# Expert rows weighted by slot and added in memory onto stored residual rows

## The chip, the cores and the metric

One core of one Trainium2 chip runs the whole kernel. The core has five engines that work side by side, each through its own list of instructions: TensorE (PE, with its weight loads as PEld), VectorE (DVE), ScalarE (ACT), GpSimd (POOL) and SyncE (SP). Sixteen DMA engines move data between HBM and the on-chip memory; SP issues plain transfers, POOL the indirect ones that gather or scatter rows by a list of row numbers. The metric is the device time of one execution in microseconds.

## The reference, cut to what matters

One inference step of a one-layer encoder over 1,024 prompt frames and 64 sample frames, 1,088 tokens of 1,024 float32 values. Attention and its residual come first and give `x`; the change is in what follows:

```python
h = rmsnorm(x, g_ffn_norm)
pg = softmax(h @ w_rg + b_rg)                # 4 groups, the best one is taken
g_idx, p_grp = argmax(pg), max(pg)
le = (h @ w_re + b_re)[group g_idx]          # 8 experts in that group
w_top, i_top = top_k(softmax(le), 2)
w_top = w_top / sum(w_top) * p_grp
# for the two experts e of a token:
hid = silu(h @ w_gate[e]) * (h @ w_up[e]) * weight
x = x + sum over both of hid @ w_down[e]     # 1024 -> 128 -> 1024
y = rmsnorm(x, g_final)
```

There are 32 experts in 4 groups; both experts of a token lie in one group.

## The kernel before, in words

The projection of the inputs fills 0 to 270 us, attention 270 to 483. From 484 to 633 us the output projection, the residual, the second norm and the router run, token tile by token tile (9 tiles of 128 tokens, the last of 64). The residual `x` stays on chip as `o_all`; the normed rows `h` go to a buffer in HBM, `h_rows`, by SP (`send_h`).

The router gives each token two experts and a rank within each, and so a slot in that expert's tile of 128 rows. One-hot matrices of slot and expert turn this into a table by matmuls (`place`, `table`, bank 4): for each expert and slot, the token's row in `h_rows` and, as a second column, its row in `y_rows`. `y_rows` has two rows for a token, one for each of its experts. Unused slots hold a number out of bounds, and their rows are skipped. Tokens that do not fit a tile go to a second loop, which here runs zero times.

Then comes the expert loop, 641 to 834.5 us, one expert at a time. Each engine has its own hand-written order:

- POOL copies the expert's row numbers to a small tile (L696), gathers its `h` rows (`gather`, L699), copies the second column (L708) and scatters finished rows (`scatter`, L713). It gathers five experts ahead; there are four buffers for each.
- PE does, for expert tt, gate and up of tt+1 (`gu`, L2030) with the transpose of hid of tt in the middle (`hd`, L2068), the transposes of the gathered rows of tt+2 (`tg`, L2021), and the down product of tt (`dn`, L2037 to L2039). The down product splits each operand in a high and a low part, hence six matmuls.
- ACT copies half of the transposed rows (`copy_gT`, L1028), half of the result (`copy_y`, L1051), forms exp(−gate) (`gate_exp`, L1034) and the high parts of hid (L1040) and of the down weights (`high_down`, L1045).
- DVE does the rest of the gate in four operations (`gate`, L1552 to L1558: plus one, reciprocal, two products), the other halves of the copies (L1547, L1564) and the low parts (L1569, L1574). In the first eight steps it also does what is left of the router's work (`count_over` to `weigh`).
- SP refills the weights. There are eight slots, each for the gate, up and down weights of one expert (3 x 512 KB); `refill` fetches gate and up (L530) as soon as an expert's gate product is done, down (L534) once its down product is done.

When the last scatter has landed, the end stage runs (840.5 to 885.8 us): SP loads, for each token tile, both rows of `y_rows` (`load_y`, L619 and L620), DVE weights each and adds it to `o_all` (`add_y`, L1620 and L1623), ACT squares and sums (`norm_f`, L1101) and takes the root (L1104), DVE inverts (L1628) and scales (L1630), SP stores (L624, the last L635).

Of the kernel before, what the change touches and what calls it, by code (L numbers as in the profile page):

```python
# [15 lines left out]
P = 128  # L16
# [29 lines left out]
def build(nc, t):  # L46

    ctx = ExitStack()
    with ctx:
# [64 lines left out]
        for name in ("e", "s", "r", "a", "hid", "hidT"):  # L114
            ex[name] = [cut(big, at + u * FE, FE) for u in range(2)]
            if name == "hidT":
                hid_h = [rounded(f"hid_h{u}", big_at, at + u * FE, FE) for u in range(2)]
            at += 2 * FE
# [8 lines left out]
        at = free0 + 4 * D  # L127
        nov = cut(big, at, 6, NE)
# [6 lines left out]
        at += NOVER  # L135
# [8 lines left out]
        for name in ("den", "pg", "inv", "e21"):  # L144
# [3 lines left out]
        at += NT * GRP  # L148
        assert at <= free0 + 6 * D

        fin = [cut(big, free0 + 7 * D + u * D, D) for u in range(2)]
# [22 lines left out]
        wd_h = rounded("wd_h", big_at, free0 + 3 * D, D)  # L174
# [6 lines left out]
        ya = [cut(fox, 2 * WSLOT + u * D, D) for u in range(4)]  # L181
        yb = [cut(fox, 2 * WSLOT + (4 + u) * D, D) for u in range(4)]
# [53 lines left out]
        vals = cut(swa, at, NT * 2 * 4).rearrange("p (n v) -> p n v", v=4)  # L236
        at += NT * 2 * 4
# [15 lines left out]
        ohv8 = cut(work, at, 4 * NE).bitcast(BF16).rearrange("p (n v e) -> p n v e", v=4, e=NE)  # L253
        at += 4 * NE
        empty = cut(work, at, 2, NE)
        at += 2 * NE
        vals_i = oh1.rearrange("p a b -> p (a b)").bitcast(I32)[:, 0:NT * 4]
# [3 lines left out]
        ohv = cut(big, free0 + 6 * D, NP_T * 2 * 4 * NE // 2).bitcast(BF16).rearrange("p (n v e) -> p n v e", v=4, e=NE)  # L261
        assert NP_T * 2 * 4 * NE // 2 <= D
# [33 lines left out]
        wgt = sb("wgt", [P, 2 * NT])  # L296
        over = sb("over", [1, NOVER + 1], I32)
# [6 lines left out]
        y_dram = nc.dram_tensor("y_rows", (2 * TOK, D), F32, kind="Internal").ap()  # L304
# [10 lines left out]
            pool_went idx_set dst_set gT_done gT_cs gT_cv gu_done e_done ev_step hid_done hidT_done hid_hi hid_lo wd_hi wd_lo dn_done y_cs y_cv  # L315
            v_idx v_g v_w v_gT v_gTc v_gu v_e v_s v_hTc v_dn v_y v_out experts_done
            f_acc f_stat f_rms f_rstd f_fin f_out_a f_out_b""".split()
# [46 lines left out]
        KO_AT = {U0[5] + 2 * i + 1: i for i in range(NT)}  # L364

# [65 lines left out]
        def _(sp):  # L431
# [104 lines left out]
            def expert(k):  # L536
                gate_up(k, k)
                down(k, k)
# [23 lines left out]
            def send_h(i, u):  # L562
                sp.wait_ge(s["h_done"], i + 1)
                sp.dma_start(h_dram[ds(i * P, P), :], hh[u]).then_inc(s["h_out_b" if u else "h_out_a"], 16)
# [21 lines left out]
            def refill(n, k, more=True):  # L586

                if more:
                    sp.wait_ge(s["gu_done"], n + 2)
                    gate_up(n + (1 + NSLOT), (k + 1) % NSLOT)  # L590
                sp.wait_ge(s["dn_done"], n + 1)
                down(n + NSLOT, k)

            sp.wait_ge(s["gu_done"], 1)
            gate_up(NSLOT, 0)
            with sp.Fori(0, NE // NSLOT - 2) as j:
                for k in range(NSLOT):
                    refill(j * NSLOT + k, k)
            sp.wait_ge(s["h_out_a"], 16 * 5)
            sp.dma_start(g_fin, row(t["g_final"], D)).then_inc(s["g_late_in"], 16)  # L600
            for n in range(NE - 2 * NSLOT, NE - NSLOT):
                refill(n, n % NSLOT, n + 1 < NE - NSLOT)
# [15 lines left out]
            def load_y(i, u, rows):  # L618
                sp.dma_start(ya[u][0:rows, :], y_dram[ds(i * P, rows), :]).then_inc(y_in[u], 16)  # L619
                sp.dma_start(yb[u][0:rows, :], y_dram[ds(i * P + TOK, rows), :]).then_inc(y_in[u], 16)  # L620

            def store(i, u):
                sp.wait_ge(s["f_fin"], i + 1)
                sp.dma_start(t["y_prompt"].rearrange("a s d -> (a s) d")[ds(i * P, P), :], fin[u]).then_inc(s["f_out_b" if u else "f_out_a"], 16)  # L624

            for i in range(4):
                load_y(i, i, P)
            for i in range(NT):
                if i + 4 < NT:
                    sp.wait_ge(s["f_acc"], i * 2 + 2)  # L630
                    load_y(i + 4, i % 4, P if i + 4 < SAMPLE else DEC)
                if i < SAMPLE:
                    store(i, i % 2)
            sp.wait_ge(s["f_fin"], NT)
            sp.dma_start(t["y_sample"].rearrange("a s d -> (a s) d"), fin[0][0:DEC, :]).then_inc(s["f_out_a"], 16)  # L635
            sp.wait_ge(s["f_out_a"], 16 * 5)
            sp.wait_ge(s["f_out_b"], 16 * 4)

        @block.gpsimd
        def _(pool):  # L640
# [53 lines left out]
            def gather(tt, k):  # L694

                pool.tensor_copy(idx[:, k:k + 1], ids[:, ds(tt * 2, 1)]).then_inc(s["idx_set"], 1)  # L696
                pool.wait_ge(s["idx_set"], tt + 1)
                pool.sem_inc(s["pool_went"], 1)
                pool.indirect_dma_start(  # L699
                    out=hg[k], out_offset=None, in_=h_dram,  # L700
                    in_offset=bass.IndirectOffsetOnAxis(ap=idx[:, k:k + 1], axis=0),
                    bounds_check=TOK - 1, oob_is_err=False).then_inc(g_in[k], 16)

            def scatter(tt, k):
                u = k
                if not (isinstance(tt, int) and tt < 4):
                    pool.wait_ge(y_out[u], (tt - u) * 4)
                pool.tensor_copy(idx[:, 4 + u:5 + u], ids[:, ds(tt * 2 + 1, 1)]).then_inc(s["dst_set"], 1)  # L708
                pool.wait_ge(s["dst_set"], tt + 1)
# [4 lines left out]
                    out=y_dram, out_offset=bass.IndirectOffsetOnAxis(ap=idx[:, 4 + u:5 + u], axis=0),  # L714
                    in_=yo[u], in_offset=None,
                    bounds_check=2 * TOK - 1, oob_is_err=False).then_inc(y_out[u], 16)

            def rows_step(tt, k, more=True):
                if more:

                    pool.wait_ge(s["gT_done"], tt * 2 + 4)
                    gather(tt + 5, (k + 1) % 4)
                scatter(tt, k)

            for tt in range(4):
                pool.sem_inc(s["idx_set"], 1)
                pool.sem_inc(s["pool_went"], 1)
                pool.indirect_dma_start(
                    out=hg[tt], out_offset=None, in_=h_dram,
                    in_offset=bass.IndirectOffsetOnAxis(ap=ids[:, 2 * tt:2 * tt + 1], axis=0),  # L730
                    bounds_check=TOK - 1, oob_is_err=False).then_inc(g_in[tt], 16)
            pool.wait_ge(s["gT_done"], 2)
            gather(4, 0)
            for tt in range(4):
                rows_step(tt, tt)
            with pool.Fori(1, NE // 4 - 2) as j:
                for k in range(4):
                    rows_step(j * 4 + k, k)
            for tt in range(NE - 8, NE):
                rows_step(tt, tt % 4, tt + 5 < NE)  # L740
# [4 lines left out]
            with pool.If(n_over > 0):  # L745
# [9 lines left out]
                with pool.Fori(0, NOVER) as k:  # L755
                    with pool.If(k < n_over):
# [10 lines left out]
                            out=y_dram, out_offset=bass.IndirectOffsetOnAxis(ap=idx[:, 1:2], axis=0),  # L767
                            in_=yo[0], in_offset=None,
                            bounds_check=2 * TOK - 1, oob_is_err=False).then_inc(s["v_out"], 16)
# [4 lines left out]
        def _(act):  # L774
# [255 lines left out]
            def gate_exp(tt, u):  # L1030
                act.wait_ge(s["gu_done"], tt + 1)
                if not (isinstance(tt, int) and tt < 2):
                    act.wait_ge(s["ev_step"], tt * 3 - 5)
                act.activation(ex["e"][u], bank[2 + u][:, 0:FE], ACT.Exp, scale=-1.0).then_inc(s["e_done"], 1)  # L1034
# [7 lines left out]
            def high_down(j, k):  # L1042

                act.wait_ge(w_in_slot[k], j * 48 + 48)
                act.activation(wd_h, wslot[k][:, 2 * D:3 * D], ACT.Copy).then_inc(s["wd_hi"], 1)  # L1045

            def copy_y(tt, u):
# [3 lines left out]
                act.activation(yo[u][:, 0:512], bank[4], ACT.Copy).then_inc(s["y_cs"], 1)  # L1051

            def estep(tt, j, k, last=2):
                high_hid(tt, k % 2)
                if last >= 1:
                    gate_exp(tt + 1, (k + 1) % 2)
                if last >= 2:
                    copy_gT(tt + 2, k % 2)
                copy_y(tt, k % 4)

                if last >= 1:
                    high_down(j + (k + 1) // NSLOT, (k + 1) % NSLOT)

# [4 lines left out]
            gate_exp(0, 0)  # L1068
            for tt in range(NSLOT):
                estep(tt, 0, tt)  # L1070
                if tt == 1:
                    act.wait_ge(s["r_exp"], 1)
                    act.activation(lg, lg, ACT.Exp).then_inc(s["r_exp"], 1)
                    act.activation(late["e21"], late["pg"], ACT.Exp).then_inc(s["r_exp"], 1)
# [8 lines left out]
            with act.If(n_over > 0):  # L1083
                with act.Fori(0, NOVER) as k:
                    with act.If(k < n_over):
# [3 lines left out]
                        act.activation(ex["e"][0], bank[2][:, 0:FE], ACT.Exp, scale=-1.0).then_inc(s["v_e"], 1)  # L1089
# [3 lines left out]
                        act.activation(yo[0][:, 0:512], bank[4], ACT.Copy).then_inc(s["v_y"], 1)  # L1093
# [3 lines left out]
            def norm_f(i, u, rows):  # L1097
                act.wait_ge(s["f_acc"], i * 2 + 2)
                if not (isinstance(i, int) and i < 2):
                    act.wait_ge(s["f_out_b" if u else "f_out_a"], (i - u) * 8)  # L1100
# [1064 lines left out]
```

## Time and profile before

| | us |
|---|---|
| median of 3 runs | 886.98 (886.81 to 889.42) |
| profiled execution | 887.76 |
| its span, first to last instruction | 885.8 |
| outside the span | 1.96 |
| expert loop | 641 to 834.5 |
| last loop matmul to first load of the end stage | 834.5 to 840.5 |
| end stage | 840.5 to 885.8 |

| engine | busy us | share of the span |
|---|---|---|
| PE | 790.2 | 89% |
| DVE | 484.4 | 55% |
| ACT | 364.3 | 41% |
| POOL | 142.3 | 16% |

The shares are means over the whole span. A stage has its own limit, and the rows further down are taken stage by stage. A timeline row gives start, duration, engine, source line, operation, output tile and input tiles, and in square brackets how long the engine had been idle and what released it. A transfer's landing is the time from its issue to its last byte.

### The profile page before, as it was taken

What the parts mean: (1) busy time and instruction counts of PE and PEld (TensorE: products, weight loads), DVE (VectorE), ACT (ScalarE), POOL (GpSimd) and SP (SyncE); (2) the same over time, 40 slices, a digit from 0 to 9 for tenths busy, and PEclk for the clock granted to TensorE, in tenths of its full rate; (3) what the DMA queues carried; (4) which work ended last, traced back from release to release, by engine and by line L of the source; (5) the groups of instructions that cost most, each with busy time, mean ns of one, the idle gap of its engine ahead of it and who ended that gap; (6) DMA issues with size and microseconds to landing.
All of it is one profiled execution on the core that took longest, in us unless ns stands there. A gap on an engine that the chain in (4) does not pass through costs nothing.

```text
span 885.8 us, 15383 instructions
## 1 busy us (share of the span) xinstructions
PE 790.2 (89%) x5582; PEld 686.6 (78%) x5582; DVE 484.4 (55%) x1271; ACT 364.3 (41%) x857; POOL 142.3 (16%) x183
## 2 busy tenths in 40 slices
PE   4999999999989998989999999999799999999500
PEld 4999999999966676776888788887588888888400
DVE  4741011111036665665776555664569877777578
ACT  5641110121145565665787244332234444444233
POOL 0000000000012314001362000000234444443200
PEclk9999999999978999999999999999999999999855
DMA  9211321123330101005000522120699999993195
GB/s 284 75 60 49 98 99 48 41 67 72 115 100 2 66 19 49 2 1 215 26 2 1 193 96 74 70 84 25 236 395 412 394 344 345 343 332 146 48 392 211
DMA packets 58616, 124.68 MB, mean 141 GB/s; under 512 B 21787, under 2 KB 29811, under 8 KB 58547
## 3 DMA queue, kind: packets, MB, share of 16 engines
q1 hardware_dynamic: 49331, 105.91, 33.5%
q0 software_dynamic: 9216, 17.85, 5.4%
q8 instruction: 44, 0.72, 0.3%
q14 instruction: 25, 0.20, 0.1%
HBM read 108.72 MB, written 30.73 MB: 157 GB/s over the span
## 4 chain that ended last, share of the span: by engine, by line
PE 77%; DVE 9%; ACT 5%; DMA 4%; issue 3%; SPq 1%; POOLq 0%; POOL 0%; DVEq 0%; ACTq 0%
PE ps L1662 34%; PE ps L2030 11%; PE ps L1893 4%; PE ps L1788 4%; PE ps L1772 4%; PE ps L2021 3%; PE ps L1869 2%; ACT big L880 2%; PE ps L2037 2%; PE ps L1880 2%; PE ps L1803 2%; PE ps L2039 2%; PE ps L2038 2%; DMA work<-in_w_in 1%; DVE big L1240 1%
## 5 line engine op out<-in xcount | busy, mean ns | idle before, releaser
L1662 PE MATMUL ps<-xh,wg_lo 128*128 128x384 f32 (+1 forms) x288 | 94.8, 329 | 0.0
L1662 PE MATMUL ps<-xh,wg_hi 128*128 128x384 f32 (+1 forms) x288 | 94.0, 326 | 0.0
L1662 PE MATMUL ps<-xl,wg_hi 128*128 128x384 f32 (+1 forms) x288 | 93.9, 326 | 0.0
L2030 PE MATMUL ps<-fox,work 128*128 128x256 f32 x320 | 74.5, 379 | 0.0
L2030 PEld LDWEIGHTS ps<-fox,work 128*128 128x128 f32 x320 | 59.2, 190 | 9.4
L1148 DVE TENSOR_SCALAR fox<-ps 128x256 f32<-128x256 f32 (+2 forms) x21 | 10.2, 486 | 96.6 <-PE ps L1662 96.6
L1788 PE MATMUL ps<-cf,big 128*128 128x128 f32 x312 | 49.9, 287 | 13.0 <-ACT big L880 11.4
L1662 PE MATMUL ps<-w_out_h,oTl 128*128 128x512 f32 x144 | 57.7, 401 | 0.4 <-DVE oTl L1375 0.4
L880 ACT ACTIVATE big<-big,nm 128x384 f32<-128x384 f32 (+7 forms) x72 | 54.1, 753 | 8.9 <-DVE nm L1240 8.5
L1662 PE MATMUL ps<-w_out_h,oTh 128*128 128x512 f32 x144 | 56.3, 391 | 0.0
L1662 PE MATMUL ps<-w_out_l,oTh 128*128 128x512 f32 x144 | 56.1, 390 | 0.0
L1662 PEld LDWEIGHTS ps<-xl,wg_hi 128*128 128x128 f32 x288 | 54.1, 188 | 0.0
L1662 PEld LDWEIGHTS ps<-xh,wg_lo 128*128 128x128 f32 x288 | 54.1, 188 | 0.0
L1662 PEld LDWEIGHTS ps<-xh,wg_hi 128*128 128x128 f32 x288 | 54.1, 188 | 0.0
L1788 PEld LDWEIGHTS ps<-cf,big 128*128 128x128 f32 x312 | 35.7, 144 | 23.1 <-ACT big L880 18.2
L806 ACT ACTIVATE fox<-ps 128x256 f32<-128x256 f32 (+2 forms) x21 | 9.2, 436 | 97.3 <-PE ps L1662 97.3
L651 POOL CAST kh<-fox 128x512 fp32r<-128x512 f32 (+1 forms) x6 | 4.0, 664 | 252.7 <-PE ps L1772 252.7
L1547 DVE COPY work<-ps 128x512 f32<-128x512 f32 x32 | 22.1, 691 | 40.6 <-PE ps L2021 40.6
L1148 DVE TENSOR_SCALAR swa<-ps 128x256 f32<-128x256 f32 (+2 forms) x11 | 5.3, 485 | 70.1 <-PE ps L1662 70.1
L941 ACT ACTIVATE big<-big,nm 128x257 f32<-128x257 f32 (+1 forms) x72 | 35.2, 491 | 16.1 <-DVE nm L1308 15.8
L1662 PE MATMUL ps<-wg_hi,xh 128*128 128x256 f32 x144 | 40.8, 283 | 0.0
L1662 PE MATMUL ps<-wg_hi,xl 128*128 128x256 f32 x144 | 40.8, 283 | 0.0
(320 smaller groups left out, 2038.6 us busy)
## 6 DMA issues: line engine op xcount, KB each, us to landing
fox<-in_w_gate SPq DMA_DIRECT2D x20, 512.0 KB, 7.7
fox<-in_w_up SPq DMA_DIRECT2D x20, 512.0 KB, 14.5
fox<-in_w_down SPq DMA_DIRECT2D x20, 512.0 KB, 21.1
fox<-y_rows SPq DMA_DIRECT2D x16, 512.0 KB, 6.4
work<-in_w_in SPq DMA_DIRECT2D x6, 1024.0 KB, 5.3
h_rows<-big SPq DMA_DIRECT2D x9, 512.0 KB, 2.7
work<-in_x_prompt SPq DMA_DIRECT2D x8, 512.0 KB, 5.3
fox<-in_w_out SPq DMA_DIRECT2D x1, 4096.0 KB, 13.5
```

The costliest lines, as they stand in the source:

```text
L880: act.activation(prob[u][:, 0:w], prob[u][:, 0:w], ACT.Exp, bias=nm[:, 2 * (n % 2) + u:2 * (n % 2) + u + 1], scale=-1.0, accum_out=rs[:, 2 ...
L941: act.activation(sprob[n % 2][:, u, lo:2 * P + 1], sscore[n % 2][:, u, lo:2 * P + 1], ACT.Exp, bias=nm[:, 2 * (n % 2) + u:1 + 2 * (n % 2) ...
L1547: dve.tensor_copy(hgT[u][:, 4:8, :], bank[1].rearrange("p (c k) -> p c k", c=4)).then_inc(s["gT_cv"], 1)
L1662: mm = pe.matmul(out, xs[a](c), ws[b](c), start=(c + k == 0), stop=(c == C - 1 and k == 2))
L1772: mm = pe.matmul(ps[u][:, at_:at_ + (m1 - m0) * P], q, key, start=(k == 0 and at_ // 512 != own // 512), stop=(k == 2), skip_group_check=True)
L1788: mm = pe.transpose(bank[b][:, (m % 4) * P:(m % 4) * P + P], prob[u][:, m * P:(m + 1) * P], ident)
L1803: mm = pe.matmul(bank[6][u * DH:u * DH + DH, 0:P], v, probT[u][n % 2][:, b * P:(b + 1) * P], start=(b == 0), stop=(b == nblk[i] - 1), skip ...
L1869: mm = pe.matmul(bank[2 * (n % 2) + u][:, at_:at_ + (m1 - m0) * P], q, key, start=(k == 0 and at_ == spans[0][0]), stop=(k == 2), skip_gro ...
L1880: mm = pe.transpose(bank[4 + u][:, b * P:(b + 1) * P], sprob[n % 2][:, u, b * P:(b + 1) * P], ident)
L1893: mm = pe.matmul(bank[6][:, (n % 2) * P + v * DH:(n % 2) * P + (v + 1) * DH], sprobT[n % 2][:, (2 * v + b) * P:(2 * v + b + 1) * P], val, ...
L2021: mm = pe.transpose(bank[c // 4][:, (c % 4) * P:(c % 4) * P + P], src[:, c, :], ident)
L2030: mm = pe.matmul(bank[2 + u][:, 0:2 * FE].rearrange("p (m f) -> p m f", m=2), hgT[u][:, c, :], wv[:, c, :, :], start=(c == 0), stop=(c == ...
```

## The change

1. The gate is one ACT activation (`Silu`) and one DVE product; DVE's plus one, reciprocal and one product go.
2. `weigh` runs ahead of the loop. The weight of each slot is formed there by 18 bf16 matmuls over one-hot matrices (three bf16 parts of each weight) into bank 6 and a DVE sum (`slot_weights`), and the two copies of the result multiply by it.
3. `y_rows` has one row for a token. SP stores the residual tile there first, ahead of the `h` store. The scatter adds onto these rows (`compute_op=ALU.add`). POOL uses the row numbers as they lie, so its index copies go, and its loop is unrolled.
4. The experts come in turns of the four groups, so that neighbouring experts hold different tokens.
5. ACT makes the high part of the next down weights right behind the high part of hid, with two buffers for it; DVE makes the low part ahead of the gate.
6. The end stage loads one row for a token straight into `o_all`, five tiles ahead; there is no add. Squares go to tiles of their own, the scaling is done in place, and the root's table is loaded before the stage.

```diff
             def send_h(i, u):
+                sp.wait_ge(s["x2_done"], (i + 1) * 2)
+                sp.dma_start(y_dram[ds(i * P, P), :], o_all[:, ds(i, 1), :].rearrange("p a n -> p (a n)")).then_inc(s["x2_out"], 16)
                 sp.wait_ge(s["h_done"], i + 1)
...
+        def expert_at(j, k):
+            return (k % GRP) * EPG + j * (NSLOT // GRP) + k // GRP
...
-            def scatter(tt, k):
-                u = k
-                if not (isinstance(tt, int) and tt < 4):
-                    pool.wait_ge(y_out[u], (tt - u) * 4)
-                pool.tensor_copy(idx[:, 4 + u:5 + u], ids[:, ds(tt * 2 + 1, 1)]).then_inc(s["dst_set"], 1)
-                pool.wait_ge(s["dst_set"], tt + 1)
+            def scatter(tt):
+                at_, u = 2 * expert_at(0, tt), tt % 4
+                if tt == 0:
+                    pool.wait_ge(s["x2_out"], 16 * NT)
+                if tt >= 4:
+                    pool.wait_ge(y_out[u], 16 * (tt // 4))
                 pool.wait_ge(s["y_cs"], tt + 1)
                 pool.wait_ge(s["y_cv"], tt + 1)
                 pool.sem_inc(s["pool_went"], 1)
                 pool.indirect_dma_start(
-                    out=y_dram, out_offset=bass.IndirectOffsetOnAxis(ap=idx[:, 4 + u:5 + u], axis=0),
+                    out=y_dram, out_offset=bass.IndirectOffsetOnAxis(ap=ids[:, at_:at_ + 1], axis=0),
                     in_=yo[u], in_offset=None,
-                    bounds_check=2 * TOK - 1, oob_is_err=False).then_inc(y_out[u], 16)
+                    bounds_check=TOK - 1, oob_is_err=False, compute_op=ALU.add).then_inc(y_out[u], 16)
...
-                act.activation(ex["e"][u], bank[2 + u][:, 0:FE], ACT.Exp, scale=-1.0).then_inc(s["e_done"], 1)
+                act.activation(ex["a"][u], bank[2 + u][:, 0:FE], ACT.Silu).then_inc(s["e_done"], 1)
...
-                act.activation(yo[u][:, 0:512], bank[4], ACT.Copy).then_inc(s["y_cs"], 1)
+                act.activation(yo[u][:, 0:512], bank[4], ACT.Copy, scale=slot_w[:, ds(e, 1)]).then_inc(s["y_cs"], 1)
...
+            act.wait_ge(s["x2_out"], 16 * NT)
+            act.wait_ge(s["w_slot"], 1)
             for tt in range(NSLOT):
...
-                dve.tensor_scalar(ex["s"][u], ex["e"][u], 1.0, None, ALU.add).then_inc(s["ev_step"], 1)
...
-                dve.reciprocal(ex["r"][u], ex["s"][u]).then_inc(s["ev_step"], 1)
...
-                dve.tensor_tensor(ex["a"][u], ex["r"][u], bank[2 + u][:, 0:FE], ALU.mult).then_inc(s["ev_step"], 1)
...
                 dve.tensor_tensor(ex["hid"][u], ex["a"][u], bank[2 + u][:, FE:2 * FE], ALU.mult).then_inc(s["hid_done"], 1)
...
+            def slot_weights():
+                dve.wait_ge(s["w_table"], 1)
+                dve.tensor_reduce(slot_w, bank[6][:, 0:3 * NE].rearrange("p (v e) -> p e v", v=3), AX.X, ALU.add).then_inc(s["w_slot"], 1)
...
             tg(0, 0, 0)
             tg(1, 0, 1)
+            pe.wait_ge(s["w_hot"], 1)
+            for n in range(2 * NT):
+                rows = P if n // 2 < SAMPLE else DEC
+                mm = pe.matmul(bank[6][:, 0:3 * NE], ohr[0:rows, n, :], ohw[0:rows, n, :, :].rearrange("p v e -> p (v e)"),
+                               start=(n == 0), stop=(n == 2 * NT - 1))
+            mm.then_inc(s["w_table"], 1)
             gu(0, 0, 0)
...
-            def add_y(i, j, u, rows):
...
-                dve.scalar_tensor_tensor(out=o, in0=ya[u][0:rows, :], scalar=wgt[0:rows, ds(i, 1)], in1=o,
-                                         op0=ALU.mult, op1=ALU.add).then_inc(s["f_acc"], 1)
...
-                dve.scalar_tensor_tensor(out=o, in0=yb[u][0:rows, :], scalar=wgt[0:rows, ds(i + NT, 1)], in1=o,
-                                         op0=ALU.mult, op1=ALU.add).then_inc(s["f_acc"], 1)
```

How the instructions stand on an engine shows what moved. On ACT, one step of the loop before (hid_h is the high part of hid, wd_h that of the down weights, big takes the activation, the last work row is the result's half):

```order
L1040 ACTIVATE hid_h_58<-ps 128x128 [waits dn_done,hidT_done]
L1034 ACTIVATE big<-ps 128x128 [waits ev_step,gu_done]
L1028 ACTIVATE work<-ps 128x512 [waits gu_done,gT_done]
L1051 ACTIVATE work<-ps 128x512 [waits y_out0,dn_done]
L1045 ACTIVATE wd_h<-fox 128x1024 [waits w_in_slot5]
```

and now:

```order
L1041 ACTIVATE hid_h_59<-ps 128x128 [waits dn_done,hidT_done]
L1046 ACTIVATE wd_h_68<-fox 128x1024 [waits w_in_slot6]
L1035 ACTIVATE big<-ps 128x128 [waits hid_done,gu_done]
L1029 ACTIVATE work<-ps 128x512 [waits gu_done,gT_done]
L1053 ACTIVATE work<-ps,big 128x512 [waits y_out1,dn_done]
```

The high part of the down weights, and with it the wait for their slot, moved from the end of the step to its second place, ahead of the activation and of both copies.

On DVE, one step of the loop before (hid_l and wd_l are the low parts; rows of registers and semaphores are left out):

```order
L1569 TENSOR_TENSOR hid_l_61<-ps,hid_h_59 128x128 [waits hid_hi]
...
L1547 COPY work<-ps 128x512 [waits gu_done,gT_done]
L1552 TENSOR_SCALAR big<-big 128x128 [waits e_done]
...
L1554 RECIPROCAL big<-big 128x128 [waits ev_step]
...
L1556 TENSOR_TENSOR big<-big,ps 128x128 [waits ev_step]
...
L1558 TENSOR_TENSOR big<-big,ps 128x128 [waits ev_step]
L1564 COPY work<-ps 128x512 [waits y_out1,dn_done]
L1574 TENSOR_TENSOR wd_l_71<-fox,wd_h 128x1024 [waits wd_hi]
```

and now:

```order
L1577 TENSOR_TENSOR hid_l_61<-ps,hid_h_59 128x128 [waits hid_hi]
...
L1582 TENSOR_TENSOR wd_l_72<-fox,wd_h_68 128x1024 [waits wd_hi]
L1565 TENSOR_TENSOR big<-big,ps 128x128 [waits e_done]
...
L1560 COPY work<-ps 128x512 [waits gu_done,gT_done]
L1572 ISA [waits y_out1,dn_done]
L1572 TENSOR_SCALAR work<-ps,big 128x512
```

The low part of the down weights went from the last place to the second, the copy of the transposed rows from the second to behind the gate, and the gate's chain of four is one row.

## Rows read from the trace of the kernel before

**Rows 1.** Stretches of the span: us, busy time of each engine (instructions), clock, DMA share, GB/s.

```profile
484.00:620.00 136.00, 132.63 (x773) 108.51 (x772) 74.33 (x245) 49.50 (x121) 0.36 (x2) 1.00 0.24 88
640.00:700.00 60.00, 56.64 (x295) 48.72 (x294) 47.74 (x110) 24.64 (x48) 23.34 (x35) 1.00 1.01 400
671.00:677.00 6.00, 4.66 (x26) 3.96 (x25) 5.69 (x15) 1.75 (x4) 2.69 (x4) 1.00 1.03 412
700.00:760.00 60.00, 60.00 (x321) 52.45 (x320) 44.23 (x83) 27.68 (x52) 25.84 (x42) 1.00 0.97 351
797.00:803.00 6.00, 6.00 (x34) 5.20 (x33) 4.46 (x10) 2.81 (x6) 2.49 (x4) 1.00 0.55 214
809.00:815.00 6.00, 6.00 (x34) 5.25 (x33) 4.46 (x9) 2.79 (x6) 1.25 (x2) 1.00 0.28 110
850.00:860.00 10.00, 0.00 (x0) 0.00 (x0) 9.72 (x12) 3.40 (x8) 0.00 (x0) 0.50 1.02 412
```

**Rows 2.** Timeline of loop steps, engines PE and DVE.

```profile
718.97 0.22 DVE L1552 TENSOR_SCALAR big<-big 128x128 f32<-128x128 f32 x1
719.22 0.95 DVE L1554 RECIPROCAL big<-big 128x128 f32<-128x128 f32 x1
720.53 0.29 DVE L1558 TENSOR_TENSOR big<-big,ps 128x128 f32<-128x128 f32 x1
721.27 0.27 PE L2068 MATMUL ps<-cf,big 128*128 128x128 f32 x1
762.11 0.27 PE L2068 MATMUL ps<-cf,big 128*128 128x128 f32 x1
```

**Rows 3.** Issues of the down weights (L534) in 696–708 us, then in 780–795.

```profile
DMA to landing us min/median/max: 19.8/20.0/20.1
...
L534 SPq DMA_DIRECT2D big<-in_w_down x1: 1979/1979/1979, 791.2 to 791.2; - x1
...
DMA to landing us min/median/max: 23.6/24.1/24.4
```

**Rows 4.** Timeline of the loop's end and the start of the end stage.

```profile
830.19 1.05 ACT L1045 ACTIVATE wd_h<-big 128x1024 fp32r<-128x1024 f32 x1
830.53 0.33 PE L2068 MATMUL ps<-cf,big 128*128 128x128 f32 x1 [0.86 <-DVE big L1558]
831.14 0.27 ACT L1040 ACTIVATE hid_h<-ps 128x128 fp32r<-128x128 f32 x1
831.27 1.23 DVE L1574 TENSOR_TENSOR wd_l<-big,wd_h 128x1024 fp32r<-128x1024 f32 x1 [0.20 <-ACT wd_h L1045]
832.75 0.50 PE L2037 MATMUL ps<-wd_h,hid_l 128*128 128x512 f32 x1 [1.90 <-DVE hid_l L1569]
834.01 0.52 PE L2039 MATMUL ps<-wd_h,hid_h 128*128 128x512 f32 x1
840.53 0.34 SPq L619 DMA_DIRECT2D fox<-y_rows  x1
```

**Rows 5.** The page's part 3, the queue of indirect transfers: packets, MB, share.

```profile
q0 software_dynamic: 9216, 17.85, 5.4%
```

**Rows 6.** Timeline of the loop's start and of the table matmuls ahead of it.

```profile
630.64 0.39 PE L1978 MATMUL ps<-big,work 128*128 128x64 bf16 x8
640.15 0.69 DVE L1547 COPY work<-ps 128x512 f32<-128x512 f32 x1 [5.83 <-PE ps L2021]
647.85 0.33 PE L2068 MATMUL ps<-cf,big 128*128 128x128 f32 x1 [0.53 <-DVE big L1558]
```

**Rows 7.** Scatters (L713), whole loop, from issue to landing.

```profile
DMA to landing us min/median/max: 3.2/7.3/8.3
```

**Rows 8.** Timeline of the end stage.

```profile
862.06 1.06 ACT L1101 ACTIVATE big<-big 128x1024 f32 x1 [2.62 <-DMA out_y_prompt<-big]
863.57 0.16 DVE L1628 RECIPROCAL st<-st 128x1 f32<-128x1 f32 x1
882.54 0.50 SPq L635 DMA_DIRECT2D out_y_sample<-big  x1
```

## What the change does to the time: the prediction

> **What bounds the kernel now.** I read the stretches first. In 700–760 us, the steady part of the expert loop, TensorE is busy 60.00 of 60 us [rows 1]; VectorE has 44.23, ScalarE 27.68, GpSimd 25.84. One expert takes (762.11 − 721.27)/7 = 5.83 us, from the transposes of two hidden tiles seven experts apart [rows 2]. So a step runs at TensorE's pace, and work taken from VectorE in it buys nothing by itself.
>
> The second look is at the transfers, which are nearly as full: 351 GB/s in the same stretch, where 412 GB/s is what a saturated one moves (671–677 and 850–860 us) [rows 1]. Which of the two gains shows in the issues of the down weights: one of 696–702 us lands 20.0 us later, one of 791.2 us lands 24.1 us later [rows 3]. The lag grew by 4.1 us over some 15 experts, 0.27 each. So something in the transfers needs 5.83 + 0.27 = 6.10 us per expert and falls behind, and the loop ends before the eight weight buffers are eaten up: that last down is there at 791.2 + 24.1 = 815.3 us, and ScalarE takes it only at 830.19 [rows 4]. These 15 us are all the slack.
>
> What falls behind is about half of the DMA engines. The mean share is 0.55 at 797–803 us and 0.28 at 809–815 [rows 1] while that down is still in flight: some engines had done their part, others not. At 412/16 = 25.75 GB/s per engine a row of 4,096 bytes takes 0.159 us. An expert's weights are 1.573 MB, 384 such rows, 24 per engine, 3.82 us. The slow half has 6.10 − 3.82 = 2.28 us of gathered and scattered rows per expert, 14.4 rows, half of them (7.2) scattered. The software queue moved 17.85 MB [rows 5] in 64 transfers, 68 rows each: that is 8.5 rows on each of 8 engines or 4.25 on each of 16, so 7.2 says that the valid rows, which fill a tile from slot 0, sit mostly on one half.
> The Trainium skill ("DMA: Bandwidth & Descriptors", The descriptor swizzle) has engines 0–7 write partitions 0–63 and engines 8–15 the others. By it slots 0 to 63 would give 8 rows a transfer instead of 7.2 and the add below 38 us instead of 34; the trace's rows lie a little under that.
>
> **The change, part by part.** The sum is made against the profiled execution: 887.76 us, 885.8 of it in the span and 1.96 outside. It lies 0.78 above the median of the runs shown.
>
> *Gate.* Three VectorE operations go, 0.22 + 0.95 + 0.29 (the removed product is like the one that stays) = 1.46 us per expert [rows 2], 46.7 us over 32. In the steady part they lie beside a full TensorE: 0. In 640–700 us TensorE has 56.64 of 60 [rows 1], so at most 3.4 us can come back. At the loop's end the gate is in the path: TensorE waited 0.86 us for the last product and 1.90 us for the last low half [rows 4]. That is 2 us where TensorE sets the loop's end, and nothing where transfers do.
>
> *Weights by slot, ahead of the loop.* By the nearest vector rows about 5 us of small VectorE operations now stand ahead of its first copy, where it was idle for 5.83 us [rows 6]: 0, and up to 5 us if the cover is short. On TensorE 18 bf16 matmuls are added; eight of a table chain took 0.39 us [rows 6], so 18 some 0.9–1.1, of which the 0.53 us that TensorE waits at the first gate [rows 6] covers half: +0.6. The weight goes into copies that are made anyway: 0; if each took 0.2 us longer, still beside TensorE.
>
> *Residual stored first.* Nine 0.5 MB stores stand in SP's queue ahead of each h store and the next input load, at 484–620 us, where 88 GB/s move and TensorE has 132.63 of 136 us [rows 1]: 0, and at most 9 × 0.524 MB/412 GB/s = 11.5 us if they had no cover. ScalarE and GpSimd wait for them some 20 us after the last has gone out: 0. Queued behind that wait are ScalarE's first high half, for which TensorE's first down waits, and the first scatter.
>
> *Order of the small steps.* The halves of the next down move ahead of the gate, with a second buffer. On VectorE this puts 1.23 us [rows 4] ahead of the product and of the copy that the next gate/up needs, in the room that the 1.46 us leave. I take 0; if the copy comes 0.2 us late in each of the 24 later steps (1.46 − 1.23 is all that is left over), 5 us. ScalarE now waits for down weights with its activation and both copies behind it, so late weights stop the whole step. GpSimd's index copies go; it is busy for 25.84 of 60: 0.
>
> *The add.* This term decides. A scatter writes a row; an add must also read the row that it adds to. No row of the trace shows an accumulating transfer. Lower bound: 0, the read lies beside the write. Upper bound: two more passes of a row, 0.318 us. I take one more pass, 0.159 us, because a pass is what the rows price. The slow engines then have 7.2 × 0.159 = 1.14 us more per expert, 7.24 instead of 6.10, against TensorE's 5.83. Slack at the start is 15 + 31 × 0.27 = 23.4 us and each expert takes 7.24 − 5.83 = 1.41 of it: from the seventeenth expert on, about 740 us, TensorE waits for weights. Some 30 scatters lie ahead of the last down: 30 × 1.14 = 34.3 us, so it lands at 815.3 + 34.3 = 849.6.
> The Trainium skill ("Collectives: The Full Stack", Why ReduceScatter is half of AllGather) says that an add costs its two source reads on one ring, not the arithmetic, at a measured ratio of 1.93. By that, an estimate, the pass would cost 0.93 of mine and the sum come out 2.4 us lower; no run here shows it yet.
>
> Behind the last down: high half 1.05, low half 1.23, product 0.29, transpose 0.33, high and low part of hid 0.27 each, six matmuls 834.53 − 832.75 = 1.78 [rows 2, 4]: 5.2, loop end 854.8. TensorE's busy share would be 5.83/7.24 = 0.81 there; with 4.66 of 6 us at 671–677 its granted clock was 1.00 [rows 1], so I charge no clock. From the loop's end to the first load of the end stage it took 834.53 to 840.53, 6.0 us [rows 4], of which 3.2 are the shortest landing of a scatter [rows 7]; a read ahead of the write adds 1.3 (estimate: half a landing, less the issue). 862.1.
>
> *End stage.* It took 840.53 to 885.8, 45.3 us. Both adds of a tile go from VectorE, which had 9.72 of 10 us at 850–860 [rows 1]; so do half of the loads, and the wait for a store ahead of the square, 2.62 us [rows 8]. Next late are the transfers: 8.5 loads and 8.5 stores of 0.524 MB at 412 GB/s are 21.6 us, plus 3.3, what the last store took (882.54 to 885.8 [rows 8]), for the first landing: 24.9. By the engines it would be 3.3 + 10 × 1.5 (863.57 − 862.06, square to reciprocal [rows 8]) + 3.3 = 21.6. I take the larger. Span 862.1 + 24.9 = 887.0, execution 889.0, beside the median **888.2**: 20 us won at the end, 21 lost in the loop and behind it.
>
> **The rivals.**
> B: the add's read costs little, up to a third of a pass; then the last down lands by 827 and TensorE sets the end. Loop end 834.53 + 0.6 − 2 − 2.8 (most of the 3.4) = 830.3, + 7.3 + 24.9 + 1.2 (outside the span, less 0.78) = 863.7; 872 with the late copies and a bare start. For it: reads and writes of a copy already overlap. Against: the slow half has no room left.
> D: the lag has another cause than slots, and rows lie on all 16 engines: 4.25 × 0.159 = 0.68 per scatter, 20.3 us, 815.3 + 20.3 + 5.2 + 7.3 + 24.9 + 1.2 = 874.2. Against it: the shares after 797 us.
> C, slower: the add costs two more passes, each row's write waiting for its own read. 815.3 + 68.6 + 5.2 + 8.6 + 24.9 + 1.2 = 923.8. It decides from 1.04 passes up, since 888.2 + 34.3 × 0.04 = 889.6. For it: a read and a write that hang together. Against: several rows can be in flight on an engine.
> E: the turns of the groups, and with them the adds of one token, do not stay apart, and scatters hold their buffers. One lands in 7.3 us [rows 7] and its buffer is wanted four experts, 23 us, later; so 0 unless a landing triples, and then the transfers are late anyway, as in C.
>
> **How the numbers follow.** A (one pass) 0.45, B 0.27, D 0.08, C with E 0.20. A's own range is 880 to 897, a quarter of 34.3 either way. A measurement of this kernel can tell about 0.3% from no change: 884.3 to 889.6, or 0.89 to 1.04 passes. A splits into 0.12 faster, 0.18 same, 0.15 slower. So faster 0.12 + 0.27 + 0.08 = 0.47, same 0.18, slower 0.15 + 0.20 = 0.35. The range takes in most of B, D and A, and stops inside C: 861 to 912.
>
> **What would show it.** A: TensorE's busy share near 0.8 from about 740 us, its waits ending with weights or with halves that waited for them; down lags over 26 us; last down near 850; end stage near 25 us. B: TensorE full until 830, lags of 20 to 25 us. C: as A, with steps of over 8 us. I am wrong in any case if the end stage takes over 30 us, if the first gate comes later than 650 us, or if TensorE waits in the loop while the weights are there.

## The result, and the profile after

| | before | after |
|---|---|---|
| median | 888.2 us (886.81 to 889.49, 4 runs) | 899.6 us (896.35 to 904.72, 4 runs) |
| profiled execution, its span | 887.76, 885.8 | 896.35, 894.5 |
| last down weights landed | 815.3 | 847.4 |
| last loop matmul ends | 834.5 | 859.1 |
| first load of the end stage | 840.5 | 867.9 |
| end stage | 45.3 | 26.6 |

The changed kernel is slower: ratio 1.0134, 95% interval 1.0082 to 1.0186. The end stage won 18.7 us, as the loop and the way out of it lost 27.4.

The stretches, columns as in [rows 1]:

```profile
484.00:620.00 136.00, 132.84 (x796) 108.55 (x794) 74.25 (x243) 48.04 (x118) 0.00 (x0) 1.00 0.35 123
640.00:700.00 60.00, 55.28 (x289) 47.40 (x288) 35.25 (x78) 25.32 (x46) 27.61 (x17) 0.99 0.95 323
700.00:760.00 60.00, 54.46 (x261) 45.81 (x262) 25.32 (x41) 22.87 (x42) 22.51 (x16) 0.93 0.94 296
760.00:820.00 60.00, 50.66 (x246) 42.55 (x246) 24.57 (x39) 21.65 (x39) 20.88 (x16) 0.91 0.94 306
```

The stores of the residual at 484–620 us are hidden, as forecast: 123 GB/s instead of 88, TensorE as busy as before. In the loop TensorE is no longer full. The transfers are as busy as before and yet move 296 GB/s instead of 351. What TensorE waited for in the loop (engine, line, tile, what it waited for: us in all, times, longest):

```profile
PE ps L2021 <- DMA fox<-in_w_down: 11.8, 7, 3.4
PE ps L2021 <- DMA swa<-in_w_down: 8.6, 4, 4.7
PE ps L2021 <- DMA big<-in_w_down: 2.3, 1, 2.3
```

These 22.7 us are the gate/up product (L2021) waiting for the last of its slot's three loads, the down weights; no other wait in the loop was over 1.2 us in all. The issues of the down weights (L545), the ninth and the last, the latter with the one of 817.6 us beside it:

```profile
L545 SPq DMA_DIRECT2D swa<-in_w_down x1: 1191/1191/1191, 650.8 to 650.8; - x1
...
DMA to landing us min/median/max: 29.8/29.8/29.8
...
L545 SPq DMA_DIRECT2D fox<-in_w_down x1: 2627/2627/2627, 817.6 to 817.6; - x1
L545 SPq DMA_DIRECT2D big<-in_w_down x1: 1727/1727/1727, 820.3 to 820.3; - x1
...
DMA to landing us min/median/max: 26.3/26.7/27.1
```

The ninth down landed at 650.8 + 29.8 = 680.6, the last at 820.3 + 27.1 = 847.4: 166.8 us for 23 experts, one every 7.25 us. In the kernel before it was 6.09 (the ninth at 654.2 + 21.0 = 675.2, the last at 815.3, the one of [rows 3]).

The end of the loop, the counterpart of [rows 4]:

```profile
839.26 2.00 PE L2021 MATMUL ps<-fox,work 128*128 128x256 f32 x8 [1.97 <-DMA fox<-in_w_down]
851.05 1.89 PE L2021 MATMUL ps<-big,work 128*128 128x256 f32 x8
853.26 1.05 ACT L1046 ACTIVATE wd_h<-big 128x1024 fp32r<-128x1024 f32 x1
858.70 0.40 PE L2030 MATMUL ps<-wd_h,hid_h 128*128 128x512 f32 x1
860.84 1.55 POOL L727 DMA_INDIRECT y_rows<-cb,big  x1 [1.38 <-DVE cb L1572]
867.95 3.91 SPq L638 DMA_DIRECT2D big<-y_rows  x5
```

TensorE last waited for weights at 839.26 us, for the third last set (812.8 + 26.4 = 839.2); the two behind it came 4.7 and 3.5 us apart, faster than it could use them. From the last matmul to the first load it took 8.9 us. The end stage, the counterpart of [rows 8]:

```profile
871.59 1.06 ACT L1102 ACTIVATE big<-big 128x1024 f32<-128x1024 f32 x1 [10.00 <-DMA big<-y_rows]
873.17 0.16 DVE L1623 RECIPROCAL rs<-nm 128x1 f32<-128x1 f32 x1 [13.29 <-ACT nm L1105]
881.24 1.06 ACT L1102 ACTIVATE big<-big 128x1024 f32<-128x1024 f32 x1 [2.29 <-DMA big<-y_rows]
891.20 0.51 SPq L643 DMA_DIRECT2D out_y_sample<-big  x1
```

### The profile page after: what moved, and what is told of

It is laid out like the page before. It is cut to its first block, busy times and chain, and to the rows that moved or that the text cites. A ratio compares the mean times of both kernels' runs of the same rounds, so it can differ in the third digit from the quotient of the medians.

```text
span 894.5 us, 15113 instructions
## 1 busy us (share of the span) xinstructions
PE 794.5 (89%) x5600; PEld 688.9 (77%) x5600; DVE 424.3 (47%) x1166; ACT 368.6 (41%) x859; POOL 154.7 (17%) x123
## 4 chain that ended last, share of the span: by engine, by line
PE 67%; DMA 17%; DVE 5%; ACT 5%; issue 3%; SPq 2%; POOLq 0%; DVEq 0%; ACTq 0%
PE ps L1654 34%; DMA fox<-in_w_down 10%; PE ps L2021 6%; PE ps L1885 4%; PE ps L1780 4%; PE ps L1764 4%; DMA swa<-in_w_down 3%; PE ps L1861 2%; ACT big L881 2%; PE ps L1872 2%; PE ps L1795 2%; PE ps L2012 1%; DMA big<-y_rows 1%; SPq L541 1%; PE ps L1644 1%
## 5 line engine op out<-in xcount | busy, mean ns | idle before, releaser
L2021 PE MATMUL ps<-fox,work 128*128 128x256 f32 x320 | 79.6, 397 | 11.8 <-DMA fox<-in_w_down 11.8
L2021 PEld LDWEIGHTS ps<-fox,work 128*128 128x128 f32 x320 | 61.4, 200 | 25.2 <-issue 11.8
L1780 PE MATMUL ps<-cf,big 128*128 128x128 f32 x312 | 48.1, 280 | 13.7 <-ACT big L881 12.1
L712 POOL DMA_INDIRECT work<-h_rows,big x16 | 20.6, 1288 | 151.6 <-issue 150.5
L942 ACT ACTIVATE big<-big,nm 128x257 f32<-128x257 f32 (+1 forms) x72 | 35.2, 491 | 16.1 <-DVE nm L1305 15.9
L1577 DVE TENSOR_TENSOR hid_l<-ps,hid_h 128x128 fp32r<-128x128 f32 x32 | 9.3, 292 | 67.9 <-ACT hid_h L1041 67.7
L1654 PE MATMUL ps<-wg_lo,xh 128*128 128x256 f32 x144 | 40.8, 283 | 0.0
```

What stands on the lines that cost most here:

```text
L712: pool.indirect_dma_start(out=hg[tt % 4], out_offset=None, in_=h_dram, in_offset=bass.IndirectOffsetOnAxis(ap=ids[:, at_:at_ + 1], axis=0) ...
L942: act.activation(sprob[n % 2][:, u, lo:2 * P + 1], sscore[n % 2][:, u, lo:2 * P + 1], ACT.Exp, bias=nm[:, 2 * (n % 2) + u:1 + 2 * (n % 2) ...
L1654: mm = pe.matmul(out, xs[a](c), ws[b](c), start=(c + k == 0), stop=(c == C - 1 and k == 2))
L1780: mm = pe.transpose(bank[b][:, (m % 4) * P:(m % 4) * P + P], prob[u][:, m * P:(m + 1) * P], ident)
L2021: mm = pe.matmul(bank[2 + u][:, 0:2 * FE].rearrange("p (m f) -> p m f", m=2), hgT[u][:, c, :], wv[:, c, :, :], start=(c == 0), stop=(c == ...
```

## The experiments

Ratios are to the kernel before, timed beside each on the same chip. "Landing step" is (landing of the last down − landing of the ninth)/23, as above.

**The change without the add.**

```diff
-                    bounds_check=TOK - 1, oob_is_err=False, compute_op=ALU.add).then_inc(y_out[u], 16)
+                    bounds_check=TOK - 1, oob_is_err=False).then_inc(y_out[u], 16)
```

> The changed kernel, with the scatter writing its rows instead of adding them (so the sums of the two expert rows and the residual are left out); all else as it is. Theory 1 (the add's read costs the transfers about one more pass per row, and the weights come late for that): the down weights land every 6.1 us again instead of 7.25, the last one near 815 us, TensorE ends the loop at 830 to 836, and the execution takes 866 to 873 us. Theory 2 (the new order does it: ScalarE waits for the down weights ahead of its activation and copies, so one late load stops the whole step): the waits stay, 885 us or more.

Measured: 866.5 us, ratio 0.9749 (0.9721 to 0.9777), landing step 6.18, last down at 817.7. Theory 1 holds: with the same order of every instruction TensorE is full again and waits for no weights. Without the add the output lacks its sums; only the time counts here.

```profile
700.00:760.00 60.00, 60.00 (x319) 52.45 (x318) 31.85 (x53) 28.17 (x52) 28.96 (x20) 1.00 0.93 342
760.00:820.00 60.00, 60.00 (x320) 52.47 (x319) 31.32 (x51) 28.46 (x53) 24.51 (x19) 1.00 0.77 285
```

The page's row of the indirect queue (packets, MB, share of 16 engines' span), first of this kernel, then of the changed one:

```profile
q0 software_dynamic: 9216, 17.85, 5.5%
```

```profile
q0 software_dynamic: 9216, 17.85, 8.3%
```

Same packets and bytes; the add makes them (0.083 x 894.5 − 0.055 x 864.5) x 16/2176 = 0.20 us longer for each of the 2,176 added rows, the waiting of packets included. Taken singly, the median packet that adds a row in the changed kernel's trace takes 0.327 us, one that copies a row 0.159: one more pass, 0.168 us. GpSimd also needs longer to issue an add, 1.55 us (row of 860.84 above) instead of 0.97 for the last scatter of this run.

**The add without the rest.**

```diff
                 sp.wait_ge(s["h_done"], i + 1)
+                for c in range(2):
+                    sp.dma_start(y_dram[ds(c * TOK + i * P, P), :], o_all[:, ds(i, 1), :].rearrange("p a n -> p (a n)")).then_inc(x_in[0], 16)
...
-                    bounds_check=2 * TOK - 1, oob_is_err=False).then_inc(y_out[u], 16)
+                    bounds_check=2 * TOK - 1, oob_is_err=False, compute_op=ALU.add).then_inc(y_out[u], 16)
```

> The kernel before, with its scatter turned into an add and nothing else of the change (the two rows of a token are first filled with the residual by 18 stores at 484 to 620 us so that there is something to add to; the output then holds the residual more often than once). Theory 1: landings every 7.25 us, the last down at 815.3 + 32 = 847, 8 us of work behind it, 8 to 9 us to the last landing, 45.3 us of end stage: 905 to 916 us. Theory 2 (the new order, not the add): 886 to 890 us.

Measured: 922.0 us, ratio 1.0377 (1.0348 to 1.0407), landing step 7.37, last down at 850.5, last matmul at 865.1, first load at 874.1, end stage 45.3. Theory 1 in kind, 6 us over its range: 14.6 us of work lay behind the last landing, not 8. With the run above this makes a square: the add costs 922.0 − 888.7 = 33 us on the kernel before and 899.6 − 866.5 = 33 on the changed one; everything else in the change gains 22 in both.

**Slots dealt to both halves.** The slot numbers of the table, 0 to 127 in order, become two interleaved runs:

```diff
-            pool.iota(slots, [[1, P]], base=0, channel_multiplier=0, allow_small_or_imprecise_dtypes=True).then_inc(s["r_id"], 1)
+            pool.iota(slots.rearrange("p (a b) -> p a b", a=2), [[1, 2], [2, P // 2]], base=0, channel_multiplier=0, allow_small_or_imprecise_dtypes=True).then_inc(s["r_id"], 1)
```

> The changed kernel, with the slots of an expert's tile dealt to both halves of the tile: rank k lies in slot 64*(k mod 2) + k/2 instead of slot k. Same rows, same adds, same bytes. Theory 1 (the rows sit on 8 of the 16 DMA engines): each engine now has 24 weight rows and 4.25 + 2 x 4.25 gathered and added rows, 36.75 x 0.159 = 5.84 us per expert, what TensorE needs; the loop ends at 830 to 838 and the execution takes 866 to 876 us. Theory 3 (the add costs in the memory or in the sum of all engines, not on one half): the down weights still land every 7 us or more and the time stays at 890 to 900.

Measured: 881.2 us, ratio 0.9902 (0.9866 to 0.9938), landing step 6.60. Between the two theories: part of the loss comes back with every add still there, but not all. TensorE still waits late in the loop:

```profile
700.00:760.00 60.00, 59.61 (x315) 51.49 (x313) 31.41 (x52) 27.95 (x51) 31.27 (x21) 1.00 1.00 328
760.00:820.00 60.00, 52.09 (x250) 44.04 (x251) 24.95 (x41) 22.35 (x41) 22.64 (x16) 0.91 0.91 302
```

I had divided 68 rows evenly. The inputs give the experts 22 to 123 rows, and if a half's slots go to its engines four at a time, all rows past 64 start again at the first engine of each half: 5.8 rows on the fullest engine, and 3.82 + 5.8 x (0.159 + 0.327) = 6.6 us. That is the measured step, so the next run deals them one at a time. The 5.8 was worked out behind the result; the next run is its test.

**Slots dealt to sixteen engines.**

```diff
-            pool.iota(slots, [[1, P]], base=0, channel_multiplier=0, allow_small_or_imprecise_dtypes=True).then_inc(s["r_id"], 1)
+            pool.iota(slots.rearrange("p (a b c d) -> p a b c d", a=2, b=2, c=8), [[8, 2], [64, 2], [1, 8], [16, 4]], base=0, channel_multiplier=0, allow_small_or_imprecise_dtypes=True).then_inc(s["r_id"], 1)
```

> The changed kernel, with rank k of an expert's rows on DMA engine k mod 16 (by the layout in which engine 8*(slot div 64) + (slot div 4) mod 8 serves a slot): 68 rows then are 4 or 5 on every engine, while two halves in plain order still put every row past 64 on two engines. Theory 1, with 0.327 us for an added row and 0.159 for any other: the fullest engine has 3.82 + 4.6 x 0.486 = 6.1 us per expert, which is what the kernel before had and hid; the down weights land every 6.0 to 6.2 us, the loop ends at 830 to 836, the execution takes 866 to 872 us. Theory 3 (the add is paid in the memory or in the sum of all engines): 6.6 us per expert as with two halves, and 878 to 884.

Measured: 864.9 us, ratio 0.9739 (0.9704 to 0.9773), landing step 6.06, a little under the range. This is the same change with another numbering of slots, and it beats both kernels. Theory 3 falls: the same adds, bytes and issues cost the loop nothing that can be told once they lie evenly (866.5 us without the adds).

```profile
640.00:700.00 60.00, 59.98 (x324) 52.17 (x323) 35.83 (x80) 26.94 (x48) 28.30 (x18) 0.98 1.03 372
700.00:760.00 60.00, 60.00 (x320) 52.47 (x320) 31.38 (x52) 28.55 (x53) 30.76 (x21) 1.00 1.04 365
760.00:820.00 60.00, 60.00 (x322) 52.60 (x321) 31.90 (x52) 28.87 (x52) 28.88 (x19) 1.00 0.85 274
```

The Trainium skill ("DMA: Bandwidth & Descriptors", The descriptor swizzle) gives the map from partitions to engines that this numbering uses. The traces agree with it in four steps: for the fullest engine, counted from the router's choices for all 32 experts by that map, 24 weight rows and its gathered and scattered rows make 6.2, 7.5, 6.7 and 6.1 us per expert for the change without the add, the change, two halves and sixteen engines; measured 6.18, 7.25, 6.60 and 6.06. For the run below the count gives 5.3; its 5.20 is no test, as is said there.

**The kernel before, dealt to sixteen engines.** The same edit of the slot numbers, on the kernel before.

> The kernel before with the same dealing of slots to all sixteen DMA engines, nothing else. Theory 1: the fullest engine falls from 6.2 to 3.82 + 4.5 x 0.318 = 5.25 us per expert, under TensorE's 5.83, so the lag of the down weights stays near 20 us instead of growing to 24; but nothing waited for them before, so the time stays: 884 to 890 us. If slots matter in another way than by the balance of the engines (a shorter last scatter, shorter gathers), up to 5 us less.

Measured: 888.3 us, ratio 0.9997 (0.9976 to 1.0018): no change, as expected, since TensorE sets the pace there. I was wrong on the lag: below TensorE's pace the queue drains, and the downs issued in 760–800 us land after 6 us instead of 24 [rows 3]. So its landing step of 5.20 is a mean of two things: 4.9 while the queue drained (677.9 to 746.6 for the ninth to the twenty-third down) and then 5.8, TensorE's pace, at which the loads are issued.

```profile
DMA to landing us min/median/max: 5.3/6.2/7.0
```

**A semaphore of its own for the down weights.** In the second of two runs the halves of the next down also go back to the end of the step on ScalarE and VectorE.

```diff
-                sp.dma_start(wslot[k][:, 2 * D:3 * D], wd[ds(e, 1)].rearrange("e f d -> (e f) d")).then_inc(w_in_slot[k], 16)
+                sp.dma_start(wslot[k][:, 2 * D:3 * D], wd[ds(e, 1)].rearrange("e f d -> (e f) d")).then_inc(d_in[k], 16)
...
-                act.wait_ge(w_in_slot[k], j * 48 + 48)
+                act.wait_ge(d_in[k], j * 16 + 16 + D_FROM[k])
...
-                pe.wait_ge(w_in_slot[k], j * 48 + 48)
+                pe.wait_ge(w_in_slot[k], j * 32 + 32)
```

> The changed kernel, with a semaphore of its own for the down weights: the gate and up product no longer waits until its slot's down weights are there too, only ScalarE's high half does. Theory 1 (transfers set the pace; my slack of 15 us was wrong because the gate product is what waits for all three loads): landings still every 7.2 us, but gate/up of an expert starts about 8 us earlier against them and the work behind the last landing shrinks from 11.7 us to 5 to 7: 890 to 896 us. Theory 2 (ScalarE's wait ahead of the activation is what holds the step): no change, 896 to 903 us, with TensorE now waiting for hid or for the high half.

> The changed kernel with a semaphore of its own for the down weights, and with the halves of the next down back at the end of the step on ScalarE and VectorE, so that neither the gate product nor the copies stand behind a late down. Theory 1 (transfers set the pace, landings every 7.25 us; what was lost behind them is the order): the work behind the last landing shrinks from 11.7 us to 5 to 8, and the early stalls come later: 890 to 897 us. Theory 2 in its strong form (the order is what costs, not the add): TensorE full again, under 880 us.

Measured: 900.3 us, ratio 1.0123 (1.0085 to 1.0161), and 899.8 us, ratio 1.0129 (1.0090 to 1.0168): nothing, twice. The first falls on Theory 2's number; its gate/up product waited 7.4 us for VectorE's copies and 16.1 us for something that the profile doesn't name. With that order undone too the waits only changed their names. The waits of the second:

```profile
PE ps L2032 <- DVE hid_l L1580: 11.1, 10, 3.1
PE ps L2025 <- DMA swa<-in_w_up: 8.7, 3, 5.3
PE ps L2025 <- DMA fox<-in_w_up: 6.4, 4, 2.8
```

So the order is not the cause, and my expectation of 4 to 10 us from it was wrong. The runs did what they were made for: the first had TensorE full until 700 us, and the work behind the last landing shrank from 11.7 us to 9.8 and 7.9.

```profile
640.00:700.00 60.00, 59.87 (x322) 52.14 (x323) 35.45 (x79) 26.52 (x47) 28.63 (x18) 0.98 0.96 328
```

But the last down came later by more than that, at 852.8 and 855.0 us instead of 847.4, and the loop ended at 862.6 and 862.9 instead of 859.1 (an execution 3.2 us under its kernel's median). The landing steps were 7.39 and 7.77 us with the same rows on the same engines, so the step is not the fullest engine's rows alone; what else is in it stays open.

**All loads of the end stage ahead of its stores**, on the kernel dealt to sixteen engines.

```diff
-            for i in range(5):
+            for i in range(NT):
                 load_y(i)
             for i in range(NT):
                 store(i)
-                if i + 5 < NT:
-                    load_y(i + 5)
```

> As the changed kernel with rows dealt to sixteen engines, and in addition all nine loads of the end stage issued ahead of the first store, where the last four stand behind stores now. Theory 1: the waits of ScalarE for loads 6 to 9 (2.3 + 1.0 + 1.2 us after the change) go, the end stage falls from 26.5 to 24 to 25.5 us: 864 to 870 us, 1 to 2.5 below the kernel with sixteen engines alone. Rival: the end stage is bound by the transfers' 8.9 MB anyway: no difference.

Measured: 864.7 us, ratio 0.9733 (0.9690 to 0.9777), against 864.9 without it: no difference that can be told. ScalarE's waits for the late loads fell from 4.9 us to 0.9, and the end stage took 25.9 us (836.71 to 862.6) instead of 26.6. The last store went out 18.9 us into the stage instead of 23.3, and its end came 7.0 us behind it instead of 3.3:

```profile
855.63 0.62 SPq L643 DMA_DIRECT2D out_y_sample<-big  x1
```

```profile
860.79 0.51 SPq L643 DMA_DIRECT2D out_y_sample<-big  x1
```

The first row is of this run, the second of the one without its edit. That fits transfers as the bound, as the prediction had it.

## Why the prediction was right or wrong

The time lies 11.4 us over the forecast and inside its range. The likeliest case, A, is what happened, but dearer: I had it at no change, and gave "faster" 0.47 against "slower" 0.35 because B looked nearer than it was. That the range held says little: 861 to 912 takes in most of B and D too.

*The add as the term that decides*: right, and shown by the square. I took one more pass, 0.159 us; a packet takes 0.168 more. Landing step 7.24 forecast, 7.25 measured; that they meet to 0.01 is luck, since the count by engines gives 7.5, the add without the rest had 7.37, and the two runs with a semaphore of their own 7.39 and 7.77. The add moved the last landing by 847.4 − 817.7 = 29.7 us, where I had 34.3, and that landing came at 847.4 instead of 849.6. The page that I had weighed against it ("Collectives: The Full Stack" in the Trainium skill, Why ReduceScatter is half of AllGather: the second source read, not the arithmetic) names nearly the same price, 1.93; the runs, with 0.327 for 0.159, have 2.06. They show the price and not its reason.

*Half of the engines*: right, and the part that was worth most. Cases B and D fall by TensorE's share (50.66 of 60 us at 760–820) and by the last landing, 847.4 where B has 827 at most and D 835.6; C falls, since the price was not two passes.

*"These 15 us are all the slack"*: wrong, and the first step that failed. I read the need for the down weights from ScalarE (830.19 us [rows 4]). But the gate/up product waits for all three loads of its slot, and in the kernel before its last one (from slot tile big) began earlier:

```profile
824.54 1.89 PE L2030 MATMUL ps<-big,work 128*128 128x256 f32 x8
```

That is 9.2 us behind the landing at 815.3; for the set before it was 5.3 (818.7 against 813.4). And the start is not as smooth as 1.41 us per expert: the ninth to twelfth down landed at 680.6, 690.1, 699.5 and 708.9 us in the changed kernel, 9.4 us apart, and the next three 4.5 to 7.1. Why the adds weigh more there stays open; the add without the rest shows it too (680.9, 690.6, 698.2, 707.7). So TensorE's first wait for weights came at 690 us, not 740:

```profile
690.29 1.97 PE L2021 MATMUL ps<-swa,work 128*128 128x256 f32 x8 [1.32 <-DMA swa<-in_w_down]
699.74 3.75 PE L2021 MATMUL ps<-fox,work 128*128 128x256 f32 x8 [3.38 <-DMA fox<-in_w_down]
```

That this cost time is not shown: the first run with a semaphore of its own had TensorE full until 700 us and took as long.

*5.2 us behind the last down*: mis-sized; it was 859.1 − 847.4 = 11.7. I let the pace of 7.24 run to the last load. The last gather went out at 827.8 us, the last sets came faster than TensorE uses them (4.7 and 3.5 us apart against 5.83), and so the loop's end hangs on the third last (839.26) plus 19.8 us, 3.4 steps of TensorE. In the add without the rest 14.6 us lay behind the last down, which landed 1.3 us behind the one before it.

*No charge for the clock*: wrong in kind. The second row above shows eight matmuls in 3.75 us behind a wait of 3.38, where they otherwise take 1.9; the granted clock of 699.7–703.5 us was 0.50, the lower of its two levels (1.2 GHz), and over 760–820 it was 0.91.

```profile
699.70:703.50 3.80, 3.76 (x9) 2.96 (x10) 0.00 (x0) 0.00 (x0) 1.32 (x2) 0.50 0.96 324
```

How much of that lay beside waiting that would have come anyway, no run tells.

*The way out of the loop*: 8.9 us instead of 7.3. The issue of an add takes 0.58 us longer than a scatter's and its landing at least 5.7 us, against 3.2 [rows 7]:

```profile
DMA to landing us min/median/max: 5.7/9.2/11.1
```

*The end stage*: 24.9 forecast, 26.6 measured, bound by what I named. Together −2.2 + 6.5 + 1.6 + 1.7 = 7.5 us (with the unrounded values) on the span. The other 3.9 us of the median are that the profiled execution of the changed kernel lies 3.2 under its median and that of the kernel before 0.8 above the one I set it against. The four runs of the changed kernel spread over 8.4 us.

*What was costed at nothing* came to nothing in sum: the stores, the slot weights (18 matmuls in 1.03 us), the gate and the order of the small steps. With all of them and without the add the loop ended at 831.6 us, where B had 830.3 and the kernel before 834.5. None of them was run alone.

## What to carry to other kernels

A transfer queue that lags a little more in each step is a stage near its bound even if nothing waits for it; work out what its slowest engine has per step before adding to it. Read the slack at the instruction that waits for the buffer first, not at the one that reads it last. Here an add in memory cost a row twice the time on its DMA engine (0.327 us for 0.159), and where rows fill a tile from one end, dealing them over all engines can be worth more than the change itself: 899.6 to 864.9 us by numbering the slots in another way.

## What the runs showed of the hardware that was not expected

- Which rows of a part-filled tile are valid decides how the DMA engines are loaded: with the same bytes and adds, slots from 0 up gave a landing step of 7.25 us, two halves 6.60, sixteen engines 6.06. Rows going to engines by partition, within a half in groups of four, is the reading that fits all three.
- In the kernel before the landing step lay 0.26 us over TensorE's 5.83, and the lag of the down weights grew from 20 to 24 us; dealt to sixteen engines it fell to 7 us within 14 experts and stayed at 5 to 8. Once the queue is drained, the lag no longer tells how much room is left.
- An accumulating indirect transfer occupied GpSimd for 1.55 us instead of 0.97, and one row of it took 0.327 us on its DMA engine instead of 0.159.
